# Expert loop: the offset rows of gate and up copied into PSUM instead of multiplied in

## The chip, the cores and the metric

One core of a Trainium2 chip runs one decoder layer. The metric is device microseconds of one execution, given as the median of several; lower is better.

## The reference, cut to what matters

544 tokens (512 of a prompt, 32 of a sample group) go through a mixer (windowed attention, short convolution, memory attention) and then through a mixture of 32 experts, of which each token takes four:

```python
logits = (x @ w_router) + b_router
top_v, top_e = lax.top_k(logits, TOP_K)          # 4 of 32
gates = softmax(top_v)
# for every expert e, over the tokens xb that chose it:
h = xb @ w_gate_up[e] + b_gate_up[e]             # 1024 -> 2048
gate = minimum(h[:, 0::2], 7.0)
up = clip(h[:, 1::2], -7.0, 7.0)
out = ((up + 1.0) * gate * sigmoid(1.702 * gate)) @ w_down[e] + b_down[e]   # 1024 -> 1024
y = h_residual + sum over the 4 experts of gates * out
```

All is in fp32. `b_gate_up[e]` is the offset row this case is about: 2048 numbers for each expert, the same for every token.

## The kernel before, in words

Up to about 250 us the mixer and the router run. After that an expert loop takes the 32 experts one after the other, with room for 104 token rows each (a branch for longer lists exists, and the data shown doesn't take it).

**Weights.** An expert has six chunks of 2 MB (four of gate and up, two of down). SP's queue loads them into six buffers, each as soon as TensorE has used its former content (`refills`, L542). A chunk is worked on in two halves. For each half ScalarE rounds the raw numbers to a high part (`high_part`, L1092, four buffers), VectorE subtracts it from the raw numbers to get a low part (`low_part`, L1696), and TensorE multiplies high by high, low by high and high by low (`products`, L2375, lines 2377 to 2379). An expert thus has 12 halves of 12 products of 512 columns each.

**Order.** The order of the instructions on each engine is written out by hand, with counting semaphores between the engines. TensorE's order in one expert is `period` (L2442): eight halves of gate and up, of which the first two belong to the head or to the expert before, and four of down. In between it transposes the expert's activations (`act_rows`, L2364) and the token rows of the next expert (`x_rows`, L2354). ScalarE (L1164) and VectorE (L1851) have orders of their own, in which each half's part stands at a fixed place. Beside the parts, ScalarE scales the last expert's result (`y_rows`), makes the sigmoid (`gate_over`, `gate_sigmoid`) and the high parts of rows (`x_high`, `act_high`); VectorE does the clipping, the products of the SwiGLU and the low parts of rows.

**PSUM.** Banks 0 to 3 take gate and up (two of each), 4 and 5 take down, 6 and 7 the transposed activations. Banks 0 and 1 also hold the transposed token rows of the next expert for a while.

**Offsets.** A table `bias_r` of 96 partitions holds all 32 rows of offsets of gate, up and down, as a high and a low part. Before the first half of each bank, `gate_up` (L2384) issues one product more (L2390): a matrix `pick_r` that is one in the rows of this expert times 512 columns of `bias_r`. It starts the bank's sum. GpSimd fills `pick_r` for the expert after next (`pick_rows`, L684), after half 9 of the 12 is used. The table is prepared in the mixer's first 40 us by ScalarE (L880, L881) and VectorE (L1326, L1328). The offsets of down are added elsewhere, once for all experts, by a product with the gates (`bias_term`).

**GpSimd.** It gathers the token rows of the expert after next from DRAM (L722, an indirect DMA), adds the result of the expert before to DRAM (L735), and in experts 2 to 6 writes a table of slots to DRAM (L706). From expert 8 on the slots come from that table; SP reads it back once, at L553, after a wait for all of its writes.

Of the kernel before, what the change touches and what calls it, by code (L numbers as in the profile page):

```python
# [30 lines left out]
P = 128  # L31
# [81 lines left out]
def build(nc, x_prompt, x_sample, mem_prompt, cache_win_k, cache_win_v, win_kT, mem_kT, cache_mem_v,  # L113
# [4 lines left out]
    with ctx:  # L118
# [38 lines left out]
        bias_r = sb("bias_r", 3 * D, F32R)  # L157
        pick_r = sb("pick_r", 2 * CAP, F32R)
# [40 lines left out]
        bias_raw = view(ring, 13632, [3 * D])  # L199
# [57 lines left out]
        ptab = moe_buf([NVC])  # L257
# [62 lines left out]
        def bias_bank(j, half):  # L320

            return banks[((4, 5) if j == 0 else (3, 7))[half]]
# [110 lines left out]
        def _(sp):  # L433
# [14 lines left out]
            for g in range(3):  # L448
                sp.dma_start(bias_raw[g * NE:(g + 1) * NE], biases).then_inc(sem("ld_b"), 16)
# [28 lines left out]
            sp.dma_start(mckT, mem_kT).then_inc(sem("ld_mck"), 16)  # L478
# [32 lines left out]

            for j in range(NTT):
# [35 lines left out]

            refill(0, 1, 2)
            for n in range(2 * UB):  # L550
# [31 lines left out]
            with sp.If(flag > 0):  # L582
                sp.wait_ge(sem("st_y"), 16 * NTT)
                sp.wait_ge(sem("ld_yl"), 16)
                e = sp.value_load(eid_i[0:1, 0:1], min_val=0, max_val=NE - 1)
                refill(0, e, n * HALVES + HALVES)
                refill(1, e, (NE - 1) * HALVES + 4)
                refill(2, e, (NE - 1) * HALVES + 6)
                with sp.Fori(0, EXTRA // UB) as it:
                    for u in range(UB):  # L590
# [5 lines left out]
                        refill(0, f, n * HALVES + 2)  # L596
                        refill(5, e, n * HALVES + 2)
                        refill(1, f, n * HALVES + 4)
                        refill(2, f, n * HALVES + 6)

# [12 lines left out]
        def _(pool):  # L613
# [5 lines left out]
            nc.gpsimd.memset(pick_r[2 * NE:P, :].bitcast(F32), 0.0).then_inc(sem("pad_rows"), 1)  # L619
            pool.wait_ge(sem("pad_rows"), 2)  # L620
# [33 lines left out]
            for j in range(1, NTT):  # L654
# [5 lines left out]
                if j == 1:  # L660
# [4 lines left out]
                    nc.gpsimd.memset(gate, 0.0)  # L665
                    nc.gpsimd.memset(ptab, 0.0).then_inc(sem("rv_clear"), 1)
                elif j == 2:
                    pool.wait_ge(sem("rv_clear"), 2)
                    nc.gpsimd.tensor_copy(ptab[:, 0:NE], c_("eye2"))
                    nc.gpsimd.tensor_copy(rv_all[:, :, :, 0], c_("tokid").rearrange("p (o j) -> p o j", o=1).broadcast_to([P, NVC, NTT])).then_inc(sem("tables_ready"), 1)  # L670

# [12 lines left out]
            def pick_rows(n, k):  # L684

                wait(pool, "w_used", (n - 2) * HALVES + 9)
                nc.gpsimd.tensor_copy(pick_r[0:2 * NE, (k % 2) * CAP:(k % 2 + 1) * CAP],  # L687
                                      ptab[0:2 * NE, bass.ds(n, 1)].broadcast_to([2 * NE, CAP])).then_inc(sem("pick_ready"), 1)
                pool.wait_ge(sem("pick_ready"), n + 1)

            pick_rows(0, 0)
# [48 lines left out]
            def head(m):  # L740
                if m:
                    slots(m, 0)
                    gather(m, 0)
                slots(m + 1, 1)
                pick_rows(m + 1, 1)
                gather(m + 1, 1)

            def period(n, k, last=False, table=False, bare=False):
# [5 lines left out]
                if not last:  # L754
                    pick_rows(n + 2, k)
# [66 lines left out]
            with pool.Else():  # L822
                head(NE)
                with pool.Fori(0, EXTRA // UB) as it:
                    for u in range(UB):
                        period(it * UB + (NE + u), u)
# [5 lines left out]
        def _(ac):  # L832
            ac.dma_start(cst[:, :], const_dram[:, 0:_C["sbias"][0]]).then_inc(sem("ld_cst"), 16)
            ac.dma_start(vecs[:, :], vectors).then_inc(sem("ld_vec"), 16)
# [1720 lines left out]
```

## Time and profile before

| | us |
|---|---|
| median of 3 runs | 1413.07 (1412.49 to 1413.92) |
| the profiled execution's own time | 1412.97 |
| its span in the profile | 1411.1 |
| TensorE, busy | 1387.0 (98%) |
| VectorE, busy | 1204.5 (85%) |
| ScalarE, busy | 1009.9 (72%) |
| GpSimd, busy | 394.8 (28%) |
| DMA, mean rate | 327 GB/s |

The busy share of TensorE says little by itself, since its products are pipelined and a product's span reaches into the next one. What one product costs is read from the distance of the starts. The share over the whole span is a mean over the mixer and the expert loop, so the loop is read by windows of one expert.

### The profile page before, as it was taken

What the parts mean: (1) busy time and instruction counts of PE and PEld (TensorE: products, weight loads), DVE (VectorE), ACT (ScalarE), POOL (GpSimd) and SP (SyncE); (2) the same over time, 40 slices, a digit from 0 to 9 for tenths busy, and PEclk for the clock granted to TensorE, in tenths of its full rate; (3) what the DMA queues carried; (4) which work ended last, traced back from release to release, by engine and by line L of the source; (5) the groups of instructions that cost most, each with busy time, mean ns of one, the idle gap of its engine ahead of it and who ended that gap; (6) DMA issues with size and microseconds to landing.
All of it is one profiled execution on the core that took longest, in us unless ns stands there. A gap on an engine that the chain in (4) does not pass through costs nothing.

```text
span 1411.1 us, 18901 instructions
## 1 busy us (share of the span) xinstructions
PE 1387.0 (98%) x6899; PEld 1022.4 (72%) x6899; DVE 1204.5 (85%) x1099; ACT 1009.9 (72%) x974; POOL 394.8 (28%) x231
## 2 busy tenths in 40 slices
PE   9999999999999999999999999999999999999995
PEld 6987656777777777777777777777777777777773
DVE  5566556999999999999999999999999999999996
ACT  5354414787777777777777777777777777777774
POOL 2022111342566652222222222222222222222203
PEclk9999998999999999999999999999999999999998
DMA  9622172999999989999999999999999999999974
GB/s 330 236 65 87 71 281 70 380 391 381 374 386 383 371 302 394 379 390 370 378 373 368 370 371 361 367 373 362 372 371 366 371 369 366 374 364 370 369 291 147
DMA packets 52375, 461.97 MB, mean 327 GB/s; under 512 B 11482, under 2 KB 15548, under 8 KB 26602
## 3 DMA queue, kind: packets, MB, share of 16 engines
q1 hardware_dynamic: 40041, 439.11, 80.3%
q0 software_dynamic: 10624, 20.42, 6.5%
q10 hardware_dynamic: 1648, 1.65, 0.4%
q8 instruction: 36, 0.59, 0.2%
q14 instruction: 26, 0.21, 0.0%
HBM read 447.41 MB, written 24.31 MB: 334 GB/s over the span
## 4 chain that ended last, share of the span: by engine, by line
PE 91%; DVE 3%; DMA 2%; issue 1%; ACT 1%; POOL 1%; SPq 0%; ACTq 0%; POOLq 0%; DVEq 0%
PE psum L2377 24%; PE psum L2378 24%; PE psum L2379 24%; PE psum L2141 4%; PE psum L2390 2%; PE psum L1978 2%; PE psum L2361 2%; PE psum L1980 2%; PE psum L1979 2%; PE psum L2372 2%; DMA area<-hn_tbl,idx_i 2%; DMA ring<-in_x_prompt 1%; PE psum L1922 1%; PE psum L1995 0%; PE psum L2075 0%
## 5 line engine op out<-in xcount | busy, mean ns | idle before, releaser
L1700 DVE TENSOR_TENSOR low<-raw,high 128x2048 fp32r<-128x2048 f32 x384 | 865.4, 2284 | 43.2 <-ACT high L1097 42.3
L1097 ACT CAST high<-raw 128x2048 fp32r<-128x2048 f32 x384 | 724.9, 1912 | 91.5 <-PE psum L2379 88.8
L2377 PE MATMUL psum<-high,area_r 128*104 128x512 f32 x1536 | 610.3, 397 | 0.9 <-DVE area_r L1771 0.9
L2378 PE MATMUL psum<-high,area_r 128*104 128x512 f32 x1536 | 603.3, 393 | 0.0
L2379 PE MATMUL psum<-low,area_r 128*104 128x512 f32 x1536 | 602.6, 392 | 0.0
L2379 PEld LDWEIGHTS psum<-low,area_r 128*104 128x104 f32 x1536 | 257.7, 168 | 97.1
L2377 PEld LDWEIGHTS psum<-high,area_r 128*104 128x104 f32 x1536 | 257.8, 168 | 91.6 <-DVE area_r L1771 1.3
L2378 PEld LDWEIGHTS psum<-high,area_r 128*104 128x104 f32 x1536 | 258.2, 168 | 90.3
L722 POOL DMA_INDIRECT area<-hn_tbl,idx_i x32 | 158.4, 4951 | 94.7 <-DVE idx_i L1667 72.0
L687 POOL CAST pick_r<-area 64x104 fp32r (+1 forms) x33 | 29.7, 899 | 462.1 <-PE psum L2379 462.0
L735 POOL DMA_INDIRECT y_tbl<-area,idx_i x31 | 62.1, 2003 | 221.9 <-ACT area L1107 199.7
L1123 ACT CAST area_r<-psum 128x416 fp32r<-128x416 f32 x64 | 32.4, 507 | 90.2 <-PE psum L2372 90.2
L1113 ACT ACTIVATE area<-psum,cst 104x512 f32<-104x512 f32 x64 | 44.1, 688 | 35.8 <-PE psum L2379 35.8
L1771 DVE TENSOR_TENSOR area_r<-psum,area_r 128x416 fp32r<-128x416 f32 x64 | 37.8, 591 | 30.9 <-ACT area_r L1123 29.7
L1107 ACT ACTIVATE area<-psum,area 104x512 f32<-104x512 f32 x62 | 39.3, 684 | 27.7 <-PE psum L2379 27.7
L634 POOL TENSOR_TENSOR ring<-ring,small 128x512 f32<-128x512 f32 (+2 forms) x18 | 24.2, 1358 | 112.3 <-DVE small L1371 112.3
L1777 DVE TENSOR_SCALAR area<-psum 104x512 f32<-104x512 f32 x64 | 44.0, 688 | 12.1 <-PE psum L2379 12.0
L2141 PE MATMUL psum<-ring,area 128*128 128x512 f32 x112 | 52.4, 601 | 0.0
L2390 PE MATMUL psum<-bias_r,pick_r 128*104 128x512 f32 x128 | 50.7, 396 | 0.7 <-DVE area_r L1766 0.7
L1119 ACT ACTIVATE area<-area,cst 104x512 f32<-104x512 f32 x64 | 47.1, 736 | 2.7
L1978 PE MATMUL psum<-area_r 128*128 128x272 f32 x160 | 47.6, 297 | 0.3 <-DVE xl L1290 0.2
L706 POOL DMA_INDIRECT slot_tbl<-wr,us x20 | 45.9, 2293 | 6.1 <-issue 6.1
(289 smaller groups left out, 1177.5 us busy)
## 6 DMA issues: line engine op xcount, KB each, us to landing
raw<-in_w_gate_up SPq DMA_DIRECT2D x128, 2048.0 KB, 11.0
raw<-in_w_down SPq DMA_DIRECT2D x64, 2048.0 KB, 11.4
ring<-in_w_in SPq DMA_DIRECT2D x7, 1024.0 KB, 15.4
ring<-in_x_prompt SPq DMA_DIRECT2D x8, 512.0 KB, 9.9
ring<-in_w_out SPq DMA_DIRECT2D x7, 512.0 KB, 4.5
ring<-in_w_mem_kv SPq DMA_DIRECT2D x2, 1024.0 KB, 9.4
ring<-in_mem_kT SPq DMA_DIRECT2D x1, 2048.0 KB, 8.6
ring<-in_cache_mem_v SPq DMA_DIRECT2D x1, 2048.0 KB, 8.3
```

The costliest lines, as they stand in the source:

```text
L706: nc.gpsimd.indirect_dma_start(slot_tbl[:, :], bass.IndirectOffsetOnAxis(ap=slot_i[0:n, i:i + 1].bitcast(U32), axis=0), slot_row[0:n, i, : ...
L722: nc.gpsimd.indirect_dma_start(xg[0:CAP, k % 2, :], None, hn_tbl[:, :], bass.IndirectOffsetOnAxis(ap=idx_i[0:CAP, k % UB:k % UB + 1].bitca ...
L735: nc.gpsimd.indirect_dma_start(y_tbl[:, :], bass.IndirectOffsetOnAxis(ap=idx_i[0:CAP, (k - 1) % UB:(k - 1) % UB + 1].bitcast(U32), axis=0) ...
L1097: nc.scalar.copy(high_w(i), raw_w(t)).then_inc(sem("w_high"), 1)
L1119: nc.scalar.activation(sg[0:CAP, fh, :], gt[0:CAP, fh, :], ACT.Sigmoid, bias=alimit[0:CAP], scale=-ALPHA).then_inc(sem("sig_ready"), 1)
L1700: v.tensor_tensor(low_w(t), raw_w(t), high_w(i), ALU.subtract).then_inc(sem("w_low"), 1)
L1978: mm(bank, wh[:, k, :], xh[:, k, cols], start=(k == 0), stop=False)
L2141: last = mm(bank[0:n, :], zT[:, t, j * P:j * P + n], wo[t][:, half * 512:(half + 1) * 512], start=(t == tiles[0]), stop=(t == tiles[-1]))
L2377: mm(bank, high, wh, start=start, stop=False)
L2378: mm(bank, low, wh, start=False, stop=False)
L2379: return mm(bank, high, wl, start=False, stop=stop)
L2390: mm(bank, pick(k), bias_r[:, q * 512:(q + 1) * 512], start=True, stop=False)
```

## The change

The rows of gate and up are no longer multiplied in. SP loads the one row of the next expert but one from DRAM to one partition of a new buffer `brow` (4 KB for gate, 4 KB for up), GpSimd spreads it over 128 partitions in four pieces of 512 columns, and ScalarE copies each piece into its PSUM bank, where the products then add to it. `pick_r`, `pick_rows` and the product at L2390 go; `bias_r` keeps the offsets of down alone. The transposed token rows move from banks 0 and 1 to banks 7 and 6, and the products never start a sum in banks 0 to 3 any more; four products ahead of the first expert set these banks up.

```diff
+            def biases_in(m, expert, part):                      # SP
+                sp.wait_ge(sem("spare_bias_in"), m * 4 + (2 * part - 1))
+                load_biases(expert, part)                        # one row of 4 KB
             def refills(n):
                 for q in (1, 2, 3, 4):
                     refill(q, n + 1, n * HALVES + (2 * q + 2))
+                biases_in(n + 2, n + 2, 0)
                 refill(0, n + 2, n * HALVES + HALVES)
+                biases_in(n + 2, n + 2, 1)
                 refill(5, n + 1, n * HALVES + HALVES + 2)
...
+            def bias_rows(n, part):                              # GpSimd
+                pool.wait_ge(sem(("ld_vec_bias0", "ld_mck_bias1")[part]), n * 16 + 32)
+                if not isinstance(n, int):
+                    seen = cst[0:1, 0:NVC * (3 + part)].rearrange("p (e c) -> p e c", c=3 + part)
+                    nc.gpsimd.tensor_copy(arrived[0:1, part:part + 1], seen[:, bass.ds(n, 1), 0])
+                for half in range(2):
+                    cols = slice(part * D + half * 512, part * D + (half + 1) * 512)
+                    nc.gpsimd.partition_broadcast(brow[:, cols], brow[0:1, cols], channels=P).then_inc(sem("bias_cast"), 1)
+            for part in range(2):                                # ahead of the first gather
+                bias_rows(0, part)
...
             def period(n, k, last=False, table=False, bare=False, overflow=False):   # GpSimd
                 if old:
                     slots(n + 2, k)
                 if not isinstance(n, int) or n > 0:
                     scatter(n, k)
                 if not last:
-                    pick_rows(n + 2, k)
+                    if overflow:
+                        bias_rows(n + 1, 0)
+                    bias_rows(n + 1, 1)
+                    pool.wait_ge(sem("w_used"), n * HALVES + 9)
...
                 if old or table:
                     gather(n + 2, k + 2, table)
+                if old and not overflow or table:
+                    bias_rows(n + 2, 0)
                 if old and isinstance(n, int) and 2 <= n < 7:
-                    table_rows((0, 3, 6, 11, 16)[n - 2], (3, 6, 11, 16, 20)[n - 2])
+                    table_rows(4 * (n - 2), 4 * (n - 1))
...
+            def bias_seed(n, q):                                 # ScalarE
+                ac.wait_ge(sem("bias_cast"), n * 4 + (q + 1))
+                if not isinstance(n, int) or n > 0:
+                    ac.wait_ge(sem("up_ready" if q % 2 else "glu_made"), n * 2 + (q // 2 - 1))
+                nc.scalar.copy(banks[q][0:CAP, :], brow[0:CAP, q * 512:(q + 1) * 512]).then_inc(sem("spare_bias_in"), 1)
             def head(m):
...
+                    ac.wait_ge(sem("pos_pe"), NTT + 2)
+                bias_seed(m, 0)
                 x_high(m)
...
                     if i == 4:
                         act_high(n, 0)
+                    if i == 6 and not last:
+                        bias_seed(n + 1, 0)
                     if i == 8 and not last:
                         act_high(n, 1)
+                    if i >= 9 and not last:
+                        bias_seed(n + 1, i - 8)
...
             def x_rows(n, k):                                    # TensorE
-                wait(pe, "glu_made", n * 2 - 1)
+                if not isinstance(n, int) or n > 0:
+                    pe.wait_ge(sem("act_low"), n * 2 - (0 if isinstance(n, int) and n == NE else 1))
...
             def gate_up(n, i, last, k):
                 if t % 2 == 0:
-                    mm(bank, pick(k), bias_r[:, q * 512:(q + 1) * 512], start=True, stop=False)
+                    pe.wait_ge(sem("spare_bias_in"), (n + d) * 4 + (q + 2))
...
             flag = pe.value_load(flag_i[0:1, 0:1], min_val=0, max_val=1)
+            for q in range(4):
+                last = mm(banks[q][0:CAP, :], bias_r[:, 0:CAP], bias_r[:, 0:512], start=True, stop=True)
+            last.then_inc(sem("pos_pe"), 1)
             head(0)
...
-            nc.scalar.copy(bias_r[2 * NE:3 * NE, 2 * D:3 * D], bias_raw[2 * NE:3 * NE, 2 * D:3 * D]).then_inc(sem("bias_high"), 1)
+            nc.scalar.copy(bias_r[2 * NE:3 * NE, :], bias_raw[2 * NE:3 * NE]).then_inc(sem("bias_high"), 1)
...
-                    v.tensor_tensor(bias_r[2 * NE:3 * NE, 2 * D:3 * D], bias_raw[2 * NE:3 * NE, 2 * D:3 * D],
-                                    bias_r[2 * NE:3 * NE, 2 * D:3 * D], ALU.subtract)
-                    v.tensor_tensor(bias_r[NE:2 * NE, 0:2 * D], bias_raw[NE:2 * NE, 0:2 * D], bias_r[NE:2 * NE, 0:2 * D],
+                    v.tensor_tensor(bias_r[2 * NE:3 * NE, :], bias_raw[2 * NE:3 * NE], bias_r[2 * NE:3 * NE, :],
                                     ALU.subtract).then_inc(sem("bias_low"), 1)
```

With `bias_r` cut to the offsets of down (1024 columns), the ScalarE copy ahead of these lines (L880) has 1024 columns where it had 3072, and the load of the table a third of its bytes.

## Rows read from the trace of the kernel before

**Rows 1.** The page: engines' busy time, the last chain, the group of the pick products.

```profile
PE 1387.0 (98%) x6899; PEld 1022.4 (72%) x6899; DVE 1204.5 (85%) x1099; ACT 1009.9 (72%) x974; POOL 394.8 (28%) x231
...
PE 91%; DVE 3%; DMA 2%; issue 1%; ACT 1%; POOL 1%; SPq 0%; ACTq 0%; POOLq 0%; DVEq 0%
...
L2390 PE MATMUL psum<-bias_r,pick_r 128*104 128x512 f32 x128 | 50.7, 396 | 0.7 <-DVE area_r L1766 0.7
```

**Rows 2.** Windows of one expert each: window, length, engines' busy (count), clock, DMA share, GB/s.

```profile
272.78:309.77 36.99, 36.54 (x173) 26.72 (x170) 36.44 (x40) 29.29 (x25) 14.46 (x4) 1.00 1.01 379
...
346.56:383.11 36.55, 36.55 (x174) 26.86 (x172) 33.46 (x26) 28.83 (x24) 20.66 (x8) 1.00 1.01 379
383.11:419.22 36.11, 36.11 (x171) 26.64 (x170) 33.44 (x26) 28.04 (x22) 24.60 (x8) 1.00 1.00 396
...
705.97:741.52 35.55, 35.55 (x166) 26.18 (x165) 32.62 (x23) 27.89 (x22) 7.95 (x5) 1.00 0.99 374
```

**Rows 3.** Timeline, one expert: the pick product, its successor, and rows around x_rows.

```profile
699.64 0.40 PE L2390 MATMUL psum<-bias_r,pick_r 128*104 128x512 f32 x1
...
699.87 0.40 PE L2377 MATMUL psum<-high,area_r 128*104 128x512 f32 x1
...
703.76 0.59 DVE L1771 TENSOR_TENSOR area_r<-psum,area_r 128x416 fp32r<-128x416 f32 x1 [0.97 <-ACT area_r L1123]
...
705.81 0.88 PE L2361 MATMUL psum<-cst,area 104*128 104x104 f32 x8
```

**Rows 4.** Instructions of L1700 and of L634: ns min/median/max, first and last start.

```profile
L1700 DVE TENSOR_TENSOR low<-raw,high x384: 2271/2284/2294, 242.6 to 1389.5; 128x2048 fp32r<-128x2048 f32 x192
...
L634 POOL TENSOR_TENSOR ring<-ring,small x18: 1034/1046/1897, 74.6 to 164.3; 128x512 f32<-128x512 f32 x11, 128x1024 f32<-128x1024 f32 x6, 128x320 f32<-128x320 f32 x1
```

**Rows 5.** Timeline of GpSimd, ahead of the expert loop and in expert 12.

```profile
233.81 0.62 POOL L673 MEMSET area<- 128x640 f32 x1
...
236.24 0.26 POOL L687 CAST pick_r<-area 64x104 fp32r<-64x104 f32 x1
240.06 1.29 POOL L722 DMA_INDIRECT area<-hn_tbl,idx_i  x1 [3.56 <-issue]
...
709.64 0.90 POOL L687 CAST pick_r<-area 64x104 fp32r x1 [17.36 <-PE psum L2379]
```

**Rows 6.** Timeline in the mixer: a GpSimd product and VectorE instructions beside and after it.

```profile
112.48 1.90 POOL L634 TENSOR_TENSOR ring<-ring,small 128x1024 f32<-128x1024 f32 x1 [1.29 <-DVE small L1371]
...
113.38 1.01 DVE L1358 TENSOR_TENSOR small<-small 128x2 f32<-128x2 f32 x1
...
114.63 0.16 DVE L1360 TENSOR_TENSOR small<-small 128x2 f32<-128x2 f32 x1
```

**Rows 7.** Timeline in the mixer: the table of offsets, and TensorE's wait behind it.

```profile
32.64 2.75 ACT L880 CAST bias_r<-ring 64x3072 fp32r<-64x3072 f32 x1
...
37.70 2.28 DVE L1328 TENSOR_TENSOR bias_r<-ring,bias_r 32x2048 fp32r<-32x2048 f32 x1
...
42.82 0.36 PE L1978 MATMUL psum<-area_r,wh 128*128 128x272 f32 x1 [0.55 <-DVE area L1323]
```

**Rows 8.** Timeline at the start of the expert loop, TensorE and ScalarE.

```profile
241.66 3.76 PE L1922 MATMUL psum<-cst 128*128 128x128 f32 x16
...
245.99 0.91 ACT L1128 CAST area_r<-psum 128x416 fp32r<-128x416 f32 x2 [0.79 <-PE psum L2361]
246.96 0.58 ACT L1137 CAST area_r<-psum 128x512 fp32r<-128x512 f32 x1
```

**Rows 9.** Waits of SP's queue, 300 to 600 us: who, for whom, total, times, longest.

```profile
SPq L456 <- PE psum L2379: 269.6, 48, 6.6
SPq L553 <- DMA slot_tbl<-wr,us: 12.2, 1, 12.2
```

**Rows 10.** Windows with a backlog of loads, and without: columns as in rows 2.

```profile
526.00:578.00 52.00, 52.00 (x247) 38.40 (x246) 48.65 (x36) 40.84 (x33) 16.94 (x8) 1.00 1.02 400
...
600.00:1200.00 600.00, 600.00 (x2761) 441.37 (x2760) 550.63 (x372) 471.08 (x371) 136.37 (x85) 1.00 0.98 370
```

More of the change, by code:

```diff
@@ L320, in bias_bank, with x_bank @@
         def bias_bank(j, half):
-            return banks[((4, 5) if j == 0 else (3, 7))[half]]
+            return banks[((4, 5) if j == 0 else (6, 7))[half]]
+        def x_bank(half):
+            return banks[7 - half]
         def bias_row(j):
@@ L510, in _, with load_biases @@
             sp.dma_start(o_convs[0].rearrange("b r (c n) -> (b r) c n", c=2), ulr[2:18]).then_inc(sem("st_out"), 16)
+            def load_biases(expert, part):
+                sp.dma_start(brow[0:1, part * D:(part + 1) * D], biases[bass.ds(expert, 1), part * D:(part + 1) * D]).then_inc(
+                    sem(("ld_vec_bias0", "ld_mck_bias1")[part]), 16)
+            sp.wait_ge(sem("ld_vec_bias0"), 16)
+            sp.wait_ge(sem("ld_mck_bias1"), 16)
+            for part in range(2):
+                load_biases(0, part)
             for j in range(NTT):
@@ L545, in refills @@
                     refill(q, n + 1, n * HALVES + (2 * q + 2))
+                biases_in(n + 2, n + 2, 0)
                 refill(0, n + 2, n * HALVES + HALVES)
+                biases_in(n + 2, n + 2, 1)
                 refill(5, n + 1, n * HALVES + HALVES + 2)
             refill(0, 1, 2)
+            for part in range(2):
+                biases_in(1, 1, part)
             for n in range(2 * UB):
@@ L585, in _ @@
                 e = sp.value_load(eid_i[0:1, 0:1], min_val=0, max_val=NE - 1)
+                for part in range(2):
+                    biases_in(NE, e, part)
                 refill(0, e, n * HALVES + HALVES)
@@ L743, in head, with period @@
                     gather(m, 0)
+                    for part in range(2):
+                        bias_rows(m, part)
                 slots(m + 1, 1)
-                pick_rows(m + 1, 1)
+                wait(pool, "w_used", (m - 1) * HALVES + 9)
                 gather(m + 1, 1)
-            def period(n, k, last=False, table=False, bare=False):
+                if not m:
+                    bias_rows(1, 0)
+            def period(n, k, last=False, table=False, bare=False, overflow=False):
                 old = not (last or table or bare)
@@ L1127, in x_high @@
                     ac.wait_ge(sem("xg_pe"), n * 2 + (half + 1))
-                    nc.scalar.copy(xH[:, 4 * half:4 * half + 4, :], split(banks[half][:, 0:4 * CAP], 4)).then_inc(sem("x_high"), 1)
+                    nc.scalar.copy(xH[:, 4 * half:4 * half + 4, :], split(x_bank(half)[:, 0:4 * CAP], 4)).then_inc(sem("x_high"), 1)
+            def bias_seed(n, q):
[3 more added lines that the diff above has]
+                nc.scalar.copy(banks[q][0:CAP, :], brow[0:CAP, q * 512:(q + 1) * 512]).then_inc(sem("spare_bias_in"), 1)
             def head(m):
@@ L1133, in head @@
                         high_part(m - 1, i, True)
+                else:
+                    ac.wait_ge(sem("pos_pe"), NTT + 2)
+                bias_seed(m, 0)
                 x_high(m)
@@ L2360, in x_rows @@
                         kk = half * 4 + q
-                        last = tr(banks[half][:, q * CAP:(q + 1) * CAP], xg[0:CAP, k % 2, kk * P:(kk + 1) * P], ident[0:CAP, 0:CAP])
+                        last = tr(x_bank(half)[:, q * CAP:(q + 1) * CAP], xg[0:CAP, k % 2, kk * P:(kk + 1) * P], ident[0:CAP, 0:CAP])
                     last.then_inc(sem("xg_pe"), 1)
@@ L2375, in products @@
             def products(bank, high, low, wh, wl, stop, start=False):
-                mm(bank, high, wh, start=start, stop=False)
-                mm(bank, low, wh, start=False, stop=False)
-                return mm(bank, high, wl, start=False, stop=stop)
-            def pick(k):
-                return pick_r[:, (k % 2) * CAP:(k % 2 + 1) * CAP]
+                mm(bank, high, wh, start=start, stop=False, skip_group_check=True)
+                mm(bank, low, wh, start=False, stop=False, skip_group_check=True)
+                return mm(bank, high, wl, start=False, stop=stop, skip_group_check=True)
             def gate_up(n, i, last, k):
-                t = half_at(i, last)[1]
+                d, t = half_at(i, last)
                 q = t // 2
@@ L2447, in period @@
                 if early is not None:
+                    pe.wait_ge(sem("gcol_ready"), early + 2)
                     bias_term(early + 1)
@@ L2450, in period @@
                 gate_up(n, 1, last, k)
-                wait(pe, "glu_made", n * 2)
                 gate_up(n, 2, last, k)
```

56 lines of the change are left out of this document (25 added, 31 removed).

## The prediction

> **What bounds the kernel now.** I read the page first: TensorE is busy 98% of the span, and 91% of the chain that ended last is its own work [rows 1]. That is no bound yet, so I cut the expert loop into windows of one expert, from one x_rows to the next [rows 2]. The first three windows are 0.4 to 0.9 us longer than the fourth, with VectorE at 33.5 to 36.4 us; the fourth to the eighth take 36.1 us, with 33.4 of VectorE; the later ones 35.55, with 32.62 of VectorE and 27.89 of ScalarE. TensorE has no gap from the third on, at a granted clock of 1.00. The reader is to see two things: the loop is paced by TensorE, and VectorE is only 35.55 - 32.62 = 2.93 us behind it. The DMA engines look full too (share 0.98), but SP's queue waited 269.6 of 300 us for TensorE to free a buffer [rows 9], so the loads are paced by TensorE.
>
> **What is taken away.** The pick product of a bank started at 699.64 and the next product at 699.87 [rows 3]: it costs 0.23 us. The 0.39 us in its row is a pipelined span and not the price. There are 128 [rows 1], four to an expert: 128 x 0.23 = 29.4 us if TensorE paces everywhere, 0.92 to an expert. The window of a later expert would go from 35.55 to 34.63, of an earlier one from 36.11 to 35.19.
>
> In the mixer, ScalarE's copy of the table loses two thirds of its 2.75 us, and VectorE one instruction of 2.28 [rows 7]; TensorE waited 0.55 us behind them at 42.82. That wait goes: -0.55. More is not to be had, since the next z product needs TensorE itself.
>
> **What is added, engine by engine.** *ScalarE:* four copies of 104x512 into PSUM. The nearest row is a copy of 512 columns at 0.58 us [rows 8]; 4 x 0.58 = 2.3 us come to 27.89, which makes 30.2 of 34.63. They stand in its order where it waits for TensorE now, one behind each high part of the last three halves, and each is issued two halves (5.6 us) before the products that need it. I cost them at nothing; if a copy of a bank were late, its full 0.58 us would be paid, 32 x 0.58 = 18.6 us over the loop for one late bank to an expert.
>
> *SP:* two loads of 4 KB to an expert, each behind a wait for a ScalarE copy. Behind them stand the refills of chunks 0 and 5. ScalarE makes the copies in the same half in which these refills wait for TensorE anyway, so nothing moves; a queue that is late by some us would still be hidden, as the 12.2 us wait for the slot table was [rows 9], in a window without a gap.
>
> *x_rows* now waits for the low part of the activations, where it waited for an earlier VectorE result. In the trace that low part ends at 703.76 + 0.59 = 704.35, and x_rows starts at about 705.6 [rows 3]: 1.2 us of cover. Nothing; 0.5 us x 31 if VectorE falls back by 1.7.
>
> *GpSimd:* four broadcasts of 512 columns to an expert (two before the wait for half 9, two behind the gather) and two one-column copies, for one cast of 0.9 us. GpSimd is busy 7.95 of 35.55 us [rows 2], so its own time is there. A broadcast is not in the trace. From below, a cast of 104 columns alone took 0.26 us; from above, the product of two streams of 512 columns took 1.04 [rows 4]. Nearest is the memset of 640 columns at 0.62 [rows 5], and I take 0.6 as an estimate. The broadcasts of a slow first expert wait for a row that queues behind 8 MB of chunks, and GpSimd's first two offset adds and slot copies stand behind them.
>
> **What the broadcasts do to VectorE** is the open price. The cast of 104 columns that took 0.26 us alone took 0.90 in the loop [rows 5], so GpSimd is held up by VectorE. The reverse is in the trace once: a two-column VectorE product that takes 0.16 us took 1.01, and ended with a 1.90 us GpSimd product at 114.38 [rows 6]. So whoever reads first keeps the other out. But of the 384 low parts, which VectorE makes from two SBUF tiles, none took longer than 2.294 us for a median of 2.284 [rows 4], beside a cast and a gather of GpSimd in each expert: GpSimd gets its turn while VectorE does something else. From below the broadcasts thus cost nothing. From above VectorE waits for each in full: 32.62 + 4 x 0.6 = 35.02, which is 0.39 over 34.63, x 24 = 9.4; in the first eight 33.44 + 2.4 = 35.84, 0.65 over 35.19, x 8 = 5.2; together 14.6 us. I take 5, nearer to the lower end, because of the 384 rows.
>
> The Trainium skill, SBUF — State Buffer, section Who interferes with whom, says that a VectorE instruction with two inputs in SBUF and a GpSimd instruction that reads SBUF exclude each other for the whole instruction, and that the one issued first wins. By that rule the upper end, 14.6 us, would be charged whenever a broadcast starts before a low part; the 1.01 us row agrees with it.
>
> **The first three experts** are not paced by TensorE alone, so the 0.92 us can't be had there in full; I take off half: 3 x 0.46 = +1.4.
>
> **The start.** TensorE gets four products ahead of x_rows(0), behind the 16 spare ones that end at 241.66 + 3.76 = 245.42 [rows 8]: 4 x 0.23 = 0.92 at full clock. The copy of bank 0 (0.58) stands ahead of x_high(0), but beside x_rows(0). The first four broadcasts stand between 233.81 and the gather at 240.06: 2.4 us for a cast of 0.26, but GpSimd was idle for 3.56 us ahead of that gather [rows 5], so the gather moves by some tenths. I take +1.0, bounds 0.5 and 4 (a broadcast at 1.29, the indirect DMA's time alone, would be 5.2 us less the idle 3.56, added to the 0.92 and the 0.58).
>
> The skill's GPSIMD Engine Reference, section Instruction dispatch, says that the first call of a freshly loaded GpSimd routine costs about 6 us with nothing to see. The first gather took 1.29 us, and no row shows such a cost. By the rule the start would be some 4 us later, at 1394.
>
> **The sum**, against the profiled execution's 1412.97 us (span 1411.1, 1.9 us around it): -29.4 - 0.55 + 1.0 + 1.4 + 5.0 = -22.6, so 1390.4. That execution is 0.1 us from the median 1413.07; I say 1390.
>
> **Rivals.**
> *A, VectorE takes over.* The broadcasts are waited for in full: TensorE's gain shrinks to 29.4 - 14.6, and the time is 1390.4 + (14.6 - 5) = 1400. For it: VectorE's 2.93 us of room. Against: the 384 rows. Chance 0.17.
> *B, slower: GpSimd's reading holds VectorE for longer than TensorE gave up.* The point is (35.55 - 32.62) / 4 = 0.73 us of VectorE's time for each broadcast. At 1.04 us it would be 32.62 + 4.16 = 36.78, or 1.23 over today's window, x 24 = 29.5; in the first eight 33.44 + 4.16 - 36.11 = 1.49, x 8 = 11.9. With +1.0 and -0.55 that is 1455; just above the point it is 1415. For it: the 1.01 us row. Against: a broadcast has one stream to read, and one partition of it. Chance 0.12.
> *C, the DMA engines pace.* 370 GB/s x 35.55 us is 13.15 MB to an expert, and 34.63 us need 380 GB/s. If 370 were the most, nothing would change: 1413. For it: the share of 0.98. Against: 400 GB/s over 52 us, when there was a backlog [rows 10]. Chance 0.05.
> *D, the gain is had in full:* -29.4 - 0.55 + 0.5 = 1383.5. It is the edge of my forecast.
>
> **How the numbers follow.** The forecast (1384 to 1397 as its own range) has 0.66. A has 0.17, all faster. B, 0.12, is slower but for some 0.01. C is no change. Within 0.2% (2.8 us, about what a measurement can tell here) are C and a little of B and A: 0.06. Slower: 0.11; faster: 0.83. The range 1383 to 1407 leaves out most of B, C, and the edges of the forecast and A, together 0.2.
>
> **What would show it.** Right: no product of L2390's kind; windows near 34.7 us from the ninth on and near 35.4 before; TensorE without gaps there; low parts that still take 2.28 us and start late by less than 0.2 us to an expert; ScalarE at about 30 us in a window; the table wait of SP longer by two broadcasts and still no gap of TensorE. Wrong: TensorE waiting for low parts, with VectorE idle while a broadcast runs (A, B); DMA rates stuck near 370 GB/s with ScalarE waiting for chunks (C); a gap at x_rows; a first product of the loop later than 249 us.

## The result, and the profile after

The changed kernel takes 1401.03 us (median of 14 runs, 1396.47 to 1410.71) beside 1413.07 for the kernel before: a ratio of 0.9922, 95% interval 0.9904 to 0.9939. Some 12 us are gained where 23 were forecast. Its profiled execution took 1399.52 us (span 1397.8), 13.45 less than that of before; I explain these 13.45; the spread of the runs is explained only in part.

The page, busy times, the chain that ended last, and the group of the broadcasts, the answer to [rows 1]:

```profile
PE 1364.7 (98%) x6775; PEld 1002.5 (72%) x6775; DVE 1211.4 (87%) x1098; ACT 1069.5 (77%) x1102; POOL 735.9 (53%) x363
...
PE 68%; DMA 7%; DVE 3%; POOL 2%; issue 2%; ACT 1%; SPq 0%; POOLq 0%; DVEq 0%; ACTq 0%
...
L703 POOL PARTITION_BROADCAST brow<-brow x128 | 231.7, 1880 | 39.2 <-DMA brow<-in_biases 33.2
```

TensorE's own work is 68% of the chain where it was 91%, and GpSimd is busy for 735.9 us where it was 394.8. The windows of experts 0, 1, 2, 4, 8, 9 and 14, from one x_rows to the next (columns as in [rows 2]):

```profile
250.31:279.65 29.34, 28.86 (x122) 21.03 (x123) 24.27 (x21) 23.23 (x24) 10.47 (x4) 0.88 0.98 382
279.65:318.28 38.63, 36.02 (x168) 26.37 (x168) 38.08 (x40) 31.36 (x29) 32.90 (x11) 1.00 1.01 376
318.28:355.56 37.28, 37.28 (x167) 27.52 (x168) 36.71 (x34) 30.44 (x27) 17.19 (x10) 0.95 1.00 355
...
391.21:426.38 35.17, 35.17 (x167) 25.97 (x166) 33.81 (x26) 29.87 (x26) 29.04 (x12) 1.00 1.01 382
...
531.90:568.63 36.73, 35.83 (x167) 25.81 (x165) 31.99 (x25) 27.89 (x25) 23.16 (x12) 1.00 0.87 339
568.63:605.30 36.67, 35.91 (x161) 25.35 (x161) 33.05 (x23) 30.31 (x27) 20.32 (x9) 1.00 1.01 403
...
745.17:779.82 34.65, 34.65 (x161) 25.50 (x160) 32.52 (x23) 29.87 (x26) 20.01 (x11) 1.00 1.00 384
```

A late expert takes 34.65 us, with no gap of TensorE and VectorE at 32.52: the picks are gone at their full price. Expert 4 takes 35.17, also as worked out. But experts 0 to 2 and 8 to 9 are 1.5 to 2.9 us longer than the windows of before less the four picks, at a lower granted clock (0.88, 0.95) or with less PE busy time than the window is long. By the starts of x_rows (n counts from 0; forecast terms as in the prediction, VectorE's 5 us spread over 32 experts):

| stretch | before | after | difference | forecast |
|---|---|---|---|---|
| start of x_rows(0) | 245.22 | 250.31 | +5.1 | +0.5 |
| x_rows(0) to (3) | 101.18 | 105.25 | +4.1 | -0.9 |
| x_rows(3) to (10) | 252.64 | 249.74 | -2.9 | -5.3 |
| x_rows(10) to (31) | 747.21 | 728.98 | -18.2 | -16.0 |
| x_rows(31) to the end | 64.85 | 63.52 | -1.3 | -0.8 |

The table books the +1.4 of "the first three experts" to experts 0 to 2; the prediction's first window starts at 272.78, which makes them experts 1 to 3, and would move 0.5 us of it one row down.

So 9.6 us were lost up to x_rows(3), 2.4 in experts 3 to 9, and 2.7 came in over the forecast afterwards. The start, in GpSimd's timeline, and TensorE's window there:

```profile
232.12 0.54 POOL L672 TENSOR_TENSOR small<-small,cst 32x1 f32<-32x1 f32 x1 [5.97 <-DVE small L1523]
238.36 2.82 POOL L703 PARTITION_BROADCAST brow<-brow  x4 [5.70 <-issue]
...
245.34 1.39 POOL L750 DMA_INDIRECT area<-hn_tbl,idx_i  x1 [1.84 <-issue]
```

```profile
250.00:255.00 5.00, 4.56 (x17) 3.57 (x18) 3.05 (x3) 2.92 (x5) 0.00 (x0) 0.50 0.77 256
```

Four broadcasts take 2.82 us (0.80 each, one starting every 0.7), but 5.70 us in which GpSimd waits for nothing that the profile shows stand ahead of them. The gather follows at 245.34 where it started at 240.06 [rows 5], x_rows(0) waits 5.23 us for it, and behind that gap TensorE is granted 0.50, its level of 1.2 GHz, in the window shown. The first product of the loop comes at 253.19, past the 249 that the prediction gave as a sign of being wrong. The waits of TensorE (244 to 610 us) and of SP, the answer to [rows 9]:

```profile
PE psum L2414 <- DMA area<-hn_tbl,idx_i: 7.2, 2, 5.2
```

```profile
SPq L576 <- DMA slot_tbl<-wr,us: 20.3, 1, 20.3
```

The second gather that TensorE waits for (2.0 us) is expert 2's. SP's wait for the table grew from 12.2 to 20.3 us.

### The profile page after: what moved, and what is told of

Its sections match the earlier page's. It is cut to its first block, busy times and chain, and to the rows that moved or that the text cites. A ratio compares the mean times of both kernels' runs of the same rounds, so it can differ in the third digit from the quotient of the medians.

```text
span 1397.8 us, 19406 instructions
## 1 busy us (share of the span) xinstructions
PE 1364.7 (98%) x6775; PEld 1002.5 (72%) x6775; DVE 1211.4 (87%) x1098; ACT 1069.5 (77%) x1102; POOL 735.9 (53%) x363
## 4 chain that ended last, share of the span: by engine, by line
PE 68%; DMA 7%; DVE 3%; POOL 2%; issue 2%; ACT 1%; SPq 0%; POOLq 0%; DVEq 0%; ACTq 0%
PE psum L2430 22%; PE psum L2432 22%; PE psum L2431 21%; DMA raw<-in_w_gate_up 5%; DMA area<-hn_tbl,idx_i 2%; DVE low L1752 2%; PE psum L2414 2%; PE psum L2425 1%; ACT high L1134 1%; POOL brow L703 1%; POOL slot_tbl L734 1%; POOL small L841 0%; DVE area L1834 0%; PE psum L2401 0%; DVE area L1874 0%
## 5 line engine op out<-in xcount | busy, mean ns | idle before, releaser
L703 POOL PARTITION_BROADCAST brow<-brow x128 | 231.7, 1880 | 39.2 <-DMA brow<-in_biases 33.2
L750 POOL DMA_INDIRECT area<-hn_tbl,idx_i x32 | 169.1, 5285 | 61.3 <-DVE idx_i L1719 34.6
L700 POOL COPY arrived<-cst 1x1 f32 x40 | 53.7, 1342 | 193.9 <-DMA brow<-in_biases 193.9
L763 POOL DMA_INDIRECT y_tbl<-area,idx_i x31 | 133.5, 4305 | 37.6 <-ACT area L1144 27.1
L1172 ACT COPY psum<-brow 104x512 f32<-104x512 f32 x128 | 75.5, 590 | 1.1 <-PE psum L2538 1.1
L734 POOL DMA_INDIRECT slot_tbl<-wr,us x20 | 60.6, 3032 | 5.4 <-issue 5.3
L741 POOL CAST idx_i<-us 104x1 int32 (+1 forms) x22 | 20.2, 916 | 77.4 <-PE psum L2432 77.4
L1837 DVE SCALAR_TENSOR_TENSOR area<-area 104x512 f32<-104x512 f32 x64 | 46.8, 731 | 2.2
```

The lines of the kernel that those rows point to most:

```text
L700: nc.gpsimd.tensor_copy(arrived[0:1, part:part + 1], seen[:, bass.ds(n, 1), 0])
L703: nc.gpsimd.partition_broadcast(brow[:, cols], brow[0:1, cols], channels=P).then_inc(sem("bias_cast"), 1)
L734: nc.gpsimd.indirect_dma_start(slot_tbl[:, :], bass.IndirectOffsetOnAxis(ap=slot_i[0:n, i:i + 1].bitcast(U32), axis=0), slot_row[0:n, i, : ...
L750: nc.gpsimd.indirect_dma_start(xg[0:CAP, k % 2, :], None, hn_tbl[:, :], bass.IndirectOffsetOnAxis(ap=idx_i[0:CAP, k % UB:k % UB + 1].bitca ...
L763: nc.gpsimd.indirect_dma_start(y_tbl[:, :], bass.IndirectOffsetOnAxis(ap=idx_i[0:CAP, (k - 1) % UB:(k - 1) % UB + 1].bitcast(U32), axis=0) ...
L1172: nc.scalar.copy(banks[q][0:CAP, :], brow[0:CAP, q * 512:(q + 1) * 512]).then_inc(sem("spare_bias_in"), 1)
```

## The experiments

Theory Q: GpSimd is what makes the change dear, first by a price of 5.7 us ahead of the broadcasts, then by a queue in experts 1 to 9, in which it is held up by VectorE and its gathers and the table come late. Rival L: VectorE is held up by the broadcasts, everywhere in the loop (rival A of the prediction). Rival W: the weights' loads and TensorE's clock alone.

Runs 1, 2, 3 and 8 were on one chip, runs 4, 7 and 10 on a second, runs 5, 6, 9 and 11 on a third, so times of different groups are compared by their ratio to the kernel before.

**1. The changed kernel again**, for comparison with runs 2, 3 and 8. 

> The changed kernel itself, beside the others of this study on one chip. All theories: about 1400 us (1396 to 1411 so far), 12 us under the kernel before. Theory 'three places': of the forecast gain of 23 us, about 5 are lost at the first broadcast of GpSimd (5.7 us before it in which its queue shows nothing), 3 to 4 in experts 0 to 2, 3 to 4 where the slot table is loaded. Theory 'one lock': VectorE and GpSimd hold each other up in every expert, and the loss is spread evenly.

1404.66 us (6 runs, 1398.49 to 1408.94), ratio to before 0.9944 (0.9931 to 0.9957). The loss isn't even: experts from 10 on take 34.65 us here too. But expert 4, at 35.17 in the first profile, takes 38.70. GpSimd's and TensorE's timelines:

```profile
411.86 1.59 POOL L815 DMA_INDIRECT y_tbl<-area,row_i  x1 [7.18 <-issue]
413.75 2.47 POOL L750 DMA_INDIRECT area<-hn_tbl,idx_i  x1 [0.30 <-issue]
```

```profile
427.07 0.93 PE L2414 MATMUL psum<-cst,area 104*128 104x104 f32 x8 [3.30 <-DMA area<-hn_tbl,idx_i]
```

The add of offset rows (L815, `add_bias`: the offsets of down, added to the result in DRAM) must wait until the scatter in the same period (L763, the result of the expert before) has landed, which went out at 393.78, behind two broadcasts and four table rows; the gather of expert 5 stands behind that add, and x_rows(5) waits 3.30 us for it. In the first profile the same gather came at 410.73 and nothing waited. So two executions of one kernel can differ by 3 us here; but this one, at 1398.49 us, is the fastest of its six, and what makes the others slower no trace shows.

**2. A broadcast in the kernel before.** In the old kernel:

```diff
+            nc.gpsimd.partition_broadcast(first[:, :], cst[0:1, 0:16], channels=P)   # nobody reads it
             pool.wait_ge(sem("group_pe"), 2)
```

> The kernel before with one broadcast of 16 columns into a tile that nobody reads, at the place where the changed kernel has its first four. If the price is the first call's: about 5.7 us of GpSimd before it, x_rows of expert 0 some 4 to 5 us later than the 245.2 of the kernel before, and the time 4 to 8 us above the kernel before (1417 to 1421; the upper half if TensorE falls to its lower level behind the gap). If the price is the four long broadcasts' or their data's: within 1 us of the kernel before.

1419.20 us (4 runs, 1418.79 to 1419.81), ratio 1.0041 (1.0027 to 1.0056). GpSimd, and the window of expert 0:

```profile
239.26 0.29 POOL L673 PARTITION_BROADCAST first<-cst  x1 [5.61 <-issue]
```

```profile
249.63:278.36 28.73, 28.60 (x127) 21.29 (x128) 24.23 (x21) 21.50 (x20) 9.65 (x4) 0.92 0.97 376
```

One broadcast of 0.29 us costs 5.9 us: 5.61 of gap move x_rows(0) by 4.4, and expert 0 is 1.3 longer at a clock of 0.92 (27.40 at 0.99 before).

**3. The first broadcasts moved into the mixer**, between two products of GpSimd that wait for VectorE:

```diff
                 if j < NTT - 1:
                     mix_scale(j)
+                if j == 2:
+                    for part in range(2):
+                        bias_rows(0, part)
```

> The four broadcasts of expert 0 stand in the mixer, between two scalings of GpSimd that wait for VectorE anyway, instead of behind the mixer's last one. If the 5.7 us before the first broadcast are a price of the first call that nothing hides: x_rows of expert 0 begins at about 245 instead of 250.3, TensorE does not fall to its lower level behind the gap, and the time is 5 to 9 us under the changed kernel (1391 to 1395). If these 5.7 us are a wait for something that only comes then (the offset rows, a signal): x_rows of expert 0 stays at 250, within 1 us of the changed kernel. If the price is paid again when the broadcast comes back after other kinds of instruction: 4 us or more stand before the broadcasts of expert 1 in both kernels, and the gain is under 3.

1398.51 us (6 runs, 1394.20 to 1404.77), 6 under run 1. x_rows(0) starts at 246.36. But the gap has a twin:

```profile
201.50 2.79 POOL L687 PARTITION_BROADCAST brow<-brow  x4 [6.84 <-issue]
211.44 0.59 POOL L672 TENSOR_TENSOR small<-small,cst 128x1 f32<-128x1 f32 x1 [7.14 <-issue]
```

The price is paid on the way back to a product as well. The mixer's last product is at 234.05, 1.9 later than in the changed kernel.

**4. One broadcast at the very start.** The line of run 2, in the changed kernel, behind GpSimd's first memset. 

> The changed kernel with one broadcast of 16 columns into a tile that nobody reads, at the start of GpSimd's work, where it waits for loads. If the 5.7 us belong to the first call of the routine and are paid once: x_rows of expert 0 at 245 to 246 instead of 250.3, the mixer unmoved (its last scaling at 232 to 233, against 234.05 in 'early'), and the time 4 to 7 us under the changed kernel. If the routine has to be brought in again after other kinds of instruction: the 5.7 us stand before the first real broadcast as before, and no gain.

1414.29 us (8 runs, 1411.57 to 1420.17), ratio 1.0008 (0.9994 to 1.0022): the whole gain is gone. The second expectation had the 6 us that stand before the first real broadcast all the same; neither had the mixer's beginning 13 us later. GpSimd's timeline, and one line's instructions in its queue (L652 are the first products):

```profile
16.29 0.29 POOL L647 PARTITION_BROADCAST first<-cst  x1 [9.74 <-issue]
25.86 3.66 POOL L652 TENSOR_TENSOR small<-small,cst 128x1 f32<-128x1 f32 x5 [9.28 <-issue]
...
251.75 2.80 POOL L705 PARTITION_BROADCAST brow<-brow  x4 [5.99 <-issue]
```

```profile
L652 POOLq MODIFY_POOL_CONFIG  x2: 109/109/109, 16.5 to 16.6; - x2
```

Such pairs in the kernel before (first line), and in the changed kernel, where the one of L841 stands behind the expert loop, ahead of the product shown:

```profile
L625 POOLq MODIFY_POOL_CONFIG  x2: 1/1/1, 8.6 to 8.6; - x2
```

```profile
L703 POOLq MODIFY_POOL_CONFIG  x2: 1/1/1, 232.6 to 232.7; - x2
...
L841 POOLq MODIFY_POOL_CONFIG  x2: 33/33/33, 1367.4 to 1367.4; - x2
...
1375.83 0.77 POOL L841 TENSOR_TENSOR small<-small,cst 128x1 f32<-128x1 f32 x1 [8.54 <-issue]
```

So it is no price of a first call but of each change of kind: 9.74 us to the broadcast, 9.28 back to products, 5.99 to broadcasts again, each with a pair of MODIFY_POOL_CONFIG in GpSimd's queue ahead of it. In the kernel before there is one such pair, at 8.6 us, ahead of the first products, and no gap behind it; the changed kernel has that one too, at 6.7. Memsets, casts and indirect DMAs between broadcasts bring none, so the loop pays nothing. Behind the loop the changed kernel pays once more, 8.54 us ahead of the product at 1375.83, mostly beside other work: from x_rows(31) to the end it takes 63.52 us, 1.3 less than before.

**5. The broadcasts in GpSimd's longest idle stretch.** Expert 0's rows are loaded right after `vc`, and `bias_rows(0, ·)` stands ahead of the first `normalise`:

```diff
+            sp.wait_ge(sem("ld_vec_bias0"), 16)
+            for part in range(2):
+                load_biases(0, part, True)
             sp.wait_ge(sem("z_pe"), 8)
...
+            for part in range(2):
+                bias_rows(0, part)
             for i in range(NU - 1):
                 normalise(i)
```

> Expert 0's rows are loaded at some 36 us and spread while GpSimd has nothing to do (24 to 73 us in the changed kernel). Theory 'change of kind', from 'early' and 'warm': GpSimd pays 5.7 to 9.7 us each time that it goes from two-stream products to broadcasts, and 7 to 9 us on the way back, not once in all. Then there is a gap of 6 us or more ahead of these broadcasts and another of 7 to 9 ahead of the first product behind them, both over before 73 us; a third one stands before expert 1's broadcasts, where GpSimd waits for the row anyway. x_rows of expert 0 at 245 to 246 as in the kernel before, and the time 5 to 9 us under the changed kernel (1392 to 1398), no later than 'early'. Theory 'first call': the same time, but no gap on the way back. If the way back is late for the first normalising product at 73 us, the mixer's end is later than 232 to 234 us by as much.

1391.74 us (5 runs, 1389.30 to 1396.67), ratio to before 0.9857 (0.9837 to 0.9877).

```profile
49.99 3.74 POOL L683 PARTITION_BROADCAST brow<-brow  x4 [26.01 <-DMA brow<-in_biases]
73.48 2.05 POOL L657 TENSOR_TENSOR ring<-ring,small 128x512 f32<-128x512 f32 x2 [19.76 <-DVE small L1424]
...
239.40 1.39 POOL L751 DMA_INDIRECT area<-hn_tbl,idx_i  x1 [4.38 <-issue]
```

Both changes of kind are hidden, and the product at 73.48 is where it was (73.42). x_rows(0) starts at 244.93, experts 0 to 2 take 100.24 us (105.25 in the changed kernel), the first at a clock of 1.00. That accounts for 10 us of the two upper rows of the table. The third change, to expert 1's broadcasts, lies in a wait for the row.

**6. Eight spare products of TensorE ahead of expert 0**, `spare(8, banks[7], ident)` on top of run 5. 

> 'idle' with eight spare products of TensorE ahead of expert 0. If TensorE's lower level behind the gap there costs what it seems to (the first products of expert 0 are 0.43 us apart instead of 0.23 for some 4 us, and VectorE, which is busy all through expert 1, begins its work so much later): 1 to 2 us under 'idle'. If x_rows of expert 0 has no gap before it any more: the spares cost up to 1 us.

1396.71 us (6 runs, 1389.18 to 1400.69), ratio 0.9870 (0.9847 to 0.9893): no difference from run 5 that these runs can tell. In the traces the spares only delay: x_rows(0) starts at 247.29 (244.93 in run 5), the first product of the loop comes at 249.53 (247.33), and expert 0 takes 26.93 us (26.83), at a clock of 1.00 in both. The profiled execution has waits for gathers and the table in experts 4 to 9, as run 1.

**7. Short broadcasts.** From expert 1 on each spreads 16 columns, and the kernel leaves the offsets of the other columns out:

```diff
+                    if not isinstance(n, int) or n > 0:
+                        cols = slice(cols.start, cols.start + 16)
                     nc.gpsimd.partition_broadcast(brow[:, cols], brow[0:1, cols], channels=P).then_inc(sem("bias_cast"), 1)
```

> From expert 1 on each broadcast spreads 16 columns instead of 512; the offsets of the other columns are left out of the result. Theory 'queue': GpSimd, not VectorE, is held up in the loop (a broadcast that takes 0.70 us alone takes up to 4), and in experts 1 to 9, where GpSimd was busy for 20 to 25 us of 36 before the change, its gathers, the adds of offset rows and the table come late. Then the short broadcasts give back most of what experts 1 to 9 lose: x_rows of expert 10 some 4 to 6 us earlier than in the changed kernel beside it, a time 4 to 6 us under it, and experts from 10 on unchanged at 34.65 us. Theory 'one lock' (VectorE waits for broadcasts all over the loop): experts from 10 on shorten too. If it is the number of broadcasts and not their length: within 1.5 us of the changed kernel.

1392.48 us (4 runs, 1390.93 to 1393.87), ratio 0.9851 (0.9836 to 0.9866). The group of the broadcasts and the windows of experts 4 and 9:

```profile
L705 POOL PARTITION_BROADCAST brow<-brow x128 | 66.5, 599 | 38.2 <-DMA brow<-in_biases 32.3 <-issue 5.7
```

```profile
390.34:425.50 35.16, 35.16 (x166) 25.96 (x165) 33.34 (x26) 29.88 (x26) 22.33 (x11) 1.00 1.01 384
...
566.20:600.85 34.65, 34.65 (x161) 25.51 (x160) 32.08 (x23) 28.69 (x26) 13.36 (x10) 1.00 1.01 395
```

Experts 4 to 9 lose nothing any more, and the runs lie within 3 us. Late experts take the same 34.65, which rival L did not allow, and neither loads nor TensorE's work were touched, which speaks against W. By the ratio it is 10 us or more under the changed kernel, more than expected: the profiled execution of that one is among its faster runs. Experts 0 to 2 still take 104.31, and x_rows(0) starts at 250.39: those are mostly the start's. Whether long broadcasts hold up VectorE in expert 1, where it is busy nearly all the time, is open: 38.63 us in the changed kernel and 37.85 here, but 37.73 in run 5 with long ones.

**8. The table ahead of the broadcasts.** The two statements at the end of GpSimd's `period` change places: `table_rows` first, `bias_rows(n + 2, 0)` after. 

> The table's last rows are written ahead of the broadcasts of expert n + 2 instead of behind them. If the 5.88 us of broadcasts hold up the table and through it SyncE's queue of weight chunks: SyncE's wait on the table falls from 20.3 us to about 13, experts 7 to 9 take 107 instead of 108.6 us or less, and the time is 2 to 4 us under the changed kernel. If the chunks are late there for another reason (the load itself, the queue's order): no difference above 1 us. If broadcasts that now come later hold up ScalarE's copies, x_rows of the next expert is later by some 1 to 3 us in five experts and the time is 2 or more above.

1400.54 us (5 runs, 1399.37 to 1404.09), ratio 0.9912 (0.9899 to 0.9925), 4 under run 1. Experts 7 to 9 take 105.0 us, their full gain (108.6 in the changed kernel, 107.2 in run 1). Expert 4 has run 1's wait again (4.0 us, 39.34).

**9. The table's rows parted as before the change**, (0, 3, 6, 11, 16, 20). 

> The changed kernel with the table's rows parted as before the change, 3, 3, 5, 5 and 4 to experts 2 to 6, where the change has 4 to each. Theory 'queue': the scatter of expert 3 stands behind one row fewer (3 to 5 us), so the add of offset rows behind it and the gather of expert 5 come earlier, and the wait of 3.3 us that x_rows of expert 5 had in 'again' goes, in the runs that have it: 1 to 3 us under the changed kernel. If the wait of SyncE on the table costs more than that, it stays: experts 8 and 9 at 36 us. If table rows aren't what makes the scatter late: within 1 us.

1396.95 us (4 runs, 1396.82 to 1397.81), ratio 0.9883 (0.9869 to 0.9898). Experts 7 to 9 take 105.0; x_rows(5) still waits, 1.2 us, with expert 4 at 36.55. The runs lie within 1 us.

What decides at the table is when SP can read it back, against x_rows(8), for the loads of the next chunks stand behind that wait in SP's queue (in the changed kernel's window of expert 8 the DMA share is 0.87):

| kernel | read back, against x_rows(8) | x_rows(7) to (10) |
|---|---|---|
| before | 4.9 us ahead | 107.8 (full gain: 105.0) |
| runs 7, 8, 9, 11 | 0.7 to 0.8 ahead | 105.0 |
| runs 1, 3 | 1.1, 1.2 behind | 107.2, 106.9 |
| changed kernel, run 5 | 3.8, 3.9 behind | 108.6, 110.1 |

**10. The gather ahead of the add of offset rows.** On top of run 8:

```diff
-                if isinstance(n, int) and 0 < n < UB:
-                    pool.wait_ge(sem("scattered"), n * 16)
-                    add_bias(n + 1)
...
                     gather(n + 2, k + 2, table)
+                if isinstance(n, int) and 0 < n < UB:
+                    pool.wait_ge(sem("scattered"), n * 16)
+                    add_bias(n + 1)
```

> GpSimd's order in experts 0 to 6 alone: the gather of expert n + 2 ahead of the add of offset rows, and the table's rows ahead of the broadcasts of expert n + 2. Theory 'queue': no wait of x_rows of experts 5 to 7 for its gather, SyncE's wait on the table back to about 13 us, experts 4 to 9 at 35.2 and 34.7 us without the losses of 3 to 4 us that 'again' and 'table' show at expert 4, so x_rows of expert 10 some 2 to 5 us earlier than in the changed kernel, and runs that lie closer together. The start and experts 0 to 2 are not touched. If the lost time there is TensorE's clock or the loads of weights, no difference above 1 us.

1415.50 us (11 runs, 1414.19 to 1419.18), 0.2% over the kernel before (ratio 1.0019, 1.0010 to 1.0028). A miss: experts 2 and 3 take 44.6 and 46.7 us. TensorE's timeline and the waits of 317 to 420 us:

```profile
353.69 0.75 PE L2430 MATMUL psum<-high,area_r 128*104 128x512 f32 x1 [6.32 <-ACT area L1268]
```

```profile
POOL area L750 <- DVE idx_i L1719: 34.1, 2, 20.9
ACT area L1268 <- DMA y_tbl<-area,row_i: 25.0, 2, 13.6
```

GpSimd now waits for expert n + 2's slots before it sends the add, ScalarE can't write the next rows to be added (L1268) until the add has landed, and TensorE waits for ScalarE. The table is no longer late (experts 7 to 9 take 105.0). Run 4, run 10 and four spare products together (

> 'warm' and 'queue' together, and four spare products of TensorE ahead of expert 0 for the gap that is left there. If the losses add up as the theory says: 1388 to 1392 us, 9 to 13 under the changed kernel, with about 2 to 3 us still lost in experts 0 to 2, where VectorE is busy all the time. If the causes stand in for each other: 1394 to 1397, no better than 'early'.

) came to 1430.03 us (4 runs, 1428.27 to 1433.42): the two losses add up.

**11. What the runs point to:** run 6, run 8's order, and the table's rows parted at (0, 2, 6, 11, 16, 20), so that the scatter of period 3 stands behind two rows only. 

> 'idle_spares', the table's rows ahead of the broadcasts, and only two of them in expert 2, where adds of offset rows still stand behind them (2, 4, 5, 5, 4). If the three losses (start, gathers of experts 4 to 6, the table) add up: 1386 to 1391, and the runs within 4 us of each other. If GpSimd has too much to do in experts 4 and 5 with five rows each: a wait of x_rows of expert 6 or 7 for its gather, and no better than 'idle'.

1389.20 us (5 runs, 1386.98 to 1390.55), ratio 0.9825 (0.9812 to 0.9837): 24 us under the kernel before, 12 under the changed one. Windows of experts 0, 1, 2, 4, 8 and 9:

```profile
247.94:274.87 26.93, 25.93 (x124) 18.69 (x122) 23.97 (x21) 23.05 (x24) 7.02 (x4) 1.00 0.99 395
274.87:313.44 38.57, 35.95 (x167) 26.34 (x168) 38.02 (x40) 31.46 (x29) 33.79 (x11) 1.00 1.02 378
313.44:350.71 37.27, 37.27 (x167) 27.46 (x168) 36.40 (x34) 30.44 (x27) 15.30 (x10) 0.95 1.01 360
...
386.35:421.52 35.17, 35.17 (x166) 25.96 (x165) 33.89 (x26) 29.89 (x26) 22.78 (x7) 1.00 1.00 385
...
527.05:562.21 35.16, 35.16 (x166) 25.96 (x165) 33.11 (x25) 29.87 (x26) 27.69 (x11) 1.00 1.00 390
562.21:596.87 34.66, 34.66 (x162) 25.51 (x161) 32.38 (x23) 29.80 (x26) 18.55 (x10) 1.00 1.01 395
```

Experts 3 to 9 have no gap left. Expert 1 still has one: x_rows(2) waits 2.4 us for its gather, and expert 2 follows at a clock of 0.95. With run 6's spares in it, x_rows(0) starts 3.0 us later than in run 5, of which 0.9 are the mixer's; the same kernel without the spares was not run.

## Why the prediction was wrong, and what of it was right

About half of the forecast gain came, and two steps failed, both on GpSimd. The first is the start, put at +1.0 us: a gap of 5.7 us ahead of the first broadcasts was not in the sum, x_rows(0) came 5.1 us later, and expert 0 ran at a lower clock behind it. The second is GpSimd's own time, put at nothing: in experts 1 to 9 its gathers and its table came late.

*Picks, -29.4: right.* 35.58 us became 34.65, 0.93 to an expert, over 21 experts in a row but for a few (728.98 us for the 21, where 34.65 each makes 727.65).

*VectorE's wait, +5: too much.* Over experts 10 to 30 only 1.3 us are above the plain price, and TensorE waited 1.7 us for low parts in the whole execution. The lock exists, and it falls mostly on the other side. Of the 128 broadcasts, 66 take 1.0 us or less; the other 62 lie beside low parts for 77% of their time on average, and bring the mean to 1.88. The low parts nearly kept their length:

```profile
L703 POOL PARTITION_BROADCAST brow<-brow x128: 792/802/5707, 238.4 to 1326.4; - x128
...
L1752 DVE TENSOR_TENSOR low<-raw,high x384: 2271/2282/2748, 242.3 to 1376.7; 128x2048 fp32r<-128x2048 f32 x192
```

Their median is within 0.002 us of that of [rows 4], and the longest is 0.45 us over the longest there; with the short broadcasts of run 7 it is 2.38. The Trainium skill, SBUF — State Buffer, section Who interferes with whom, has both directions, and the engine that issues first wins; here GpSimd waits for VectorE, whose low parts stand one behind the other, far longer (up to 5.71 us a broadcast) than the reverse (0.45).

*GpSimd, "its own time is there", put at nothing: the step that failed in experts 1 to 9.* I read its room in a late expert (7.95 of 35.55) when [rows 2] show 24.60 of 36.11 in expert 4, where the table is written and the scatter and gather stand in the same queue. And I took 0.6 us for a broadcast, near its price alone (0.7 to 0.8), though [rows 5] show a cast going from 0.26 to 0.90 in the loop. *The wait for the table, "still hidden"* fell with it: before, the read-back was 4.9 us ahead of x_rows(8), and that was all the room. Part of this is not the broadcasts': the change also parts the table's rows 4, 4, 4, 4 and 4 instead of 3, 3, 5, 5 and 4, which the prediction doesn't price, and run 9 undoes that alone, at a ratio of 0.9883 where the changed kernel has 0.9922 and 0.9944.

*The start, +1.0, bounds 0.5 and 4: the largest miss, +5.1, though the mixer before it was 1.2 us shorter.* The terms given for the upper bound add up to 3.1 and not to 4 (5.2 - 3.56 + 0.92 + 0.58). The bounds came from rows in which GpSimd never changes kind, so the price of a change was not in them. The Trainium skill's GPSIMD Engine Reference, section Instruction dispatch, gives about 6 us for the first call of a freshly loaded routine with nothing to see in the profile; I weighed it and set it aside because no row of before showed it. The trace agrees with it at that place, 5.70 and 5.61 us; the runs go further, since the price comes at each change and was up to 9.74 (run 4). By that rule I had 1394 for the sum; it left out what follows the gap: the lower clock, which costs expert 0 1.3 us (run 2).

*The first three experts, +1.4* (4.1 over before, where 0.9 under it was expected). Run 5 shows that the start can make all of it: with x_rows(0) on time and a clock of 1.00 they take 100.24, 0.9 under before. But run 11, with 1.00 in expert 0 as well, takes 102.77. In both, x_rows(2) waits (1.7 and 2.4 us) for a gather that starts 0.99 us after VectorE's slots; whether TensorE's clock falls behind that gap (1.00 in runs 1 and 5, 0.95 in the changed kernel and run 11) is worth another 1.3 us or more and was not settled.

*The mixer, -0.55:* GpSimd's last product is 1.2 us earlier. *ScalarE, SP, x_rows: right;* no wait of TensorE for a copy into PSUM shows up, and x_rows waits for the low part of the activations 0.35 us at most. (By [rows 3] x_rows starts at 705.81, so its cover was 1.46 us and not 1.2.)

*The rivals.* A's time of 1400 came out, but not its mechanism: TensorE is hardly held by VectorE. B and C did not happen (382 to 393 GB/s in experts 11 to 14). The forecast's 1390 is what the change gives when its two GpSimd costs are moved (run 11), in part by luck: by the stretches of the table run 11 still loses 4.7 us up to x_rows(3) and has 4.5 over the forecast behind it.

## What to carry to other kernels

When work goes to an engine that seems idle, read its room in every stage, in the windows where its queue is fullest, and ask what stands behind the new instructions in that queue. On GpSimd look for MODIFY_POOL_CONFIG in its queue: each change between products and broadcasts had a gap of 5.6 us or more here, so place such changes where the engine idles for 20 us anyway. A bound drawn from rows holds only for what the rows contain; when a documented price is missing from them, ask whether the trace could have shown it at all.

## What the runs showed of the hardware

- GpSimd pays for each change of kind between products of two streams and broadcasts, in both directions: 5.61 to 5.99 us in a quiet stretch, 6.84 and 7.14 in the mixer, 9.74 and 9.28 while the first loads ran, and 8.54 behind the expert loop. Whether loads make it longer was not tried. The pair of MODIFY_POOL_CONFIG ahead of a program's first products shows no such gap.
- A broadcast from one partition to 128 takes 0.80 us for 512 columns and 0.29 for 16, alone; four of 512 in a row took 2.82. Beside VectorE's low parts it took up to 5.71.
- Behind a gap of 5.2 us on TensorE the granted clock was 0.50 over the next 5 us (changed kernel); in run 2 the gap of GpSimd moved x_rows(0) by 4.4 us and cost 5.9.
- GpSimd's indirect DMA instructions vary as much in the loop: the 20 of the table took 0.87 to 5.71 us each, and 0.90 to 5.43 before the change. What stretches them was not tried.
